# Projections of 512 tokens laid between expert sums: tasks at half turns instead of whole turns, eight branch products ahead of the sums instead of twelve

### What is the reference?

```python
D_MODEL = 1024; BRANCH_WIDTH = 512; P_HEADS = 8; P_NKEYS = 128; P_TOPK = 16; P_BLOCK = 128

def token_mixers(h, lp, S_a0, S_c0, latent):
    ...
    ga, gb, gc = jnp.split(jax.nn.sigmoid(pg), N_BRANCH, axis=-1)
    wb = lp['w_branch']
    merged = ga * (ya @ wb[0]) + gb * (yb @ wb[1]) + gc * (yc @ wb[2])
    return merged @ lp['w_out'], S_a, S_c

def peer_ffn(h, lp):
    ...
    def block(hb):
        q = (hb @ lp['p_wq']).reshape(P_BLOCK, P_HEADS, 2, P_KEY_DIM // 2)
        s1 = jnp.einsum('thd,nd->thn', q[:, :, 0], lp['p_key1'])
        s2 = jnp.einsum('thd,nd->thn', q[:, :, 1], lp['p_key2'])
        v1, i1 = lax.top_k(s1, P_TOPK)
        v2, i2 = lax.top_k(s2, P_TOPK)
        cand = (v1[..., :, None] + v2[..., None, :]).reshape(P_BLOCK, P_HEADS, P_TOPK * P_TOPK)
        sc, ci = lax.top_k(cand, P_TOPK)
        expert = ...
        gate = jax.nn.softmax(sc.astype(jnp.float32), axis=-1)
        act = jax.nn.gelu(jnp.einsum('td,thkd->thk', hb, u_tab[expert]))
        return jnp.einsum('thk,thkd->td', gate * act, v_tab[expert])
    return lax.map(block, h.reshape(-1, P_BLOCK, D)).reshape(B, T, D)

def trunk_layer(x, mod, lp, S_a0, S_c0, latent):
    ...
    x = x + g1 * mix
    h = rms_norm(x, lp['norm2']) * (1 + sc2) + sh2
    x = x + g2 * peer_ffn(h, lp)
```

### What does the change do?

The tasks get a place by half turn: TensorE does them after the fourth and after the eighth row of a turn, at most three branch products or two output or query products at a time. Eight branch products come ahead of the sums, sixteen in half turns 0 to 6, the eight output products in half turns 8 to 13, the sum of squares in 15, the queries in 18 to 23. VectorE and ScalarE follow one half turn later. The banks for the tasks are handed out in order of use, SyncE loads gates two weight pairs later in its order than it did, the norm's root has a buffer of its own, and the transposes, scores and routing of chunks 1 to 3 move to other turns. The amount of computation is the same.

```diff
@@ -2289,6 +2289,8 @@
 
 
 PAIRS = 3 * KD // 2
+GROUPS, GW, GRING = 1, 4 * P, 4
+LOADS = PAIRS + 2 * KD
 
 
 RING = 8
...
         diag = sb("diag", [P, RING, P])
         RINGW = 4
         w, mg = K.early_w, K.early_gate
-        part = sb("part", [P, 2, LS])
+        part = sb("part", [P, 2, GW])
         acc = sb("acc", [P, D])
-        sq_f, rstd_f = mg[:, 2:4].rearrange("p a t -> p (a t)").rearrange("p (k t) -> p k t", k=KD), mg[:, 1, 0:P]
+        sq_f, rstd_f = acc[:].rearrange("p (k t) -> p k t", k=KD), sb("rstd_f", [P, P])[:]
 
         hs_ = sb("hs", [P, KD, LS])
         y_tok = sb("y_tok", [P, D])
-        q_s = K.Y[:].rearrange("p b k t -> p (b k t)")[:, 0:KD * LS].rearrange("p (k t) -> p k t", k=KD)
+        h_tok1 = part[:].rearrange("p a t -> p (a t)")
+        rstd = sb("rstd", [P, GW])
+        q_s = K.Y[:].rearrange("p b k t -> p (b k) t")[:, 0:KD]
...
@@ -2370,44 +2373,91 @@
             return PART_AT.get((c, i + 1) if i + 1 < TURNS else (c + 1, 0))
 
         LAST = [slice(0, 2), slice(2, 4), slice(4, 6), slice(6, 7), slice(7, 8)]
-        EARLY = 12
-        AFTER = {t: [("branch", i) for i in range(EARLY + 4 * t, EARLY + 4 * t + 4)] for t in range(3)}
-        AFTER.update({3 + t: [("out", 2 * t), ("out", 2 * t + 1)] for t in range(4)})
-        AFTER[7] = [("sums", 0)]
-        AFTER.update({8 + t: [("q", 2 * t), ("q", 2 * t + 1)] for t in range(4)})
-        AFTER[12] = [("tok", 1), ("scores", 1)]
+        EARLY = 8
+        BRANCHES = 3 * KD
+        HALVES = 2 * TURNS
+        TASKS = {}
+
+        def plan(what, first, at):
+            c, h = at[0]
+            for x, n in enumerate(at[1]):
+                for _ in range(n):
+                    TASKS.setdefault((c + (h + x) // HALVES, (h + x) % HALVES), []).append((what, first))
+                    first += 1
+
+        plan("branch", EARLY, ((0, 0), [2, 2, 3, 2, 2, 3, 2]))
+        plan("out", 0, ((0, 8), [1, 1, 2] * 2))
+        plan("sums", 0, ((0, 15), [1]))
+        plan("q", 0, ((0, 18), [1, 1, 2] * 2))
+        plan("tok", 1, ((0, 24), [1]))
+        plan("scores", 1, ((0, 25), [1]))
+        plan("tok", 2, ((1, 4), [1]))
+        plan("scores", 2, ((1, 12), [1]))
+        plan("tok", 3, ((2, 5), [1]))
+        plan("scores", 3, ((2, 6), [1]))
         BY_VECTOR = (2, 6)
-        TILE = {"branch": 0, "out": 3 * KD, "sums": 4 * KD, "q": 4 * KD + 1}
+
+
+        USERS = [("scores", 0)] + [("branch", i) for i in range(EARLY)] + [
+            task for at in sorted(TASKS) for task in TASKS[at] if task[0] != "tok"] + [("scores", 4)]
+        since = lambda n: n - max(m for m in range(n) if USERS[m][0] == "scores") - 1
+        BANK = {task: since(n) % 4 for n, task in enumerate(USERS) if task[0] != "scores"}
...
 
         def tile(what, i):
-            return tiles[:, (TILE[what] + i) % 4]
+            return tiles[:, BANK[what, i], 0:GW]
+
...
-                    if n < PAIRS:
-                        ins = sp.dma_start(wpair(n), A["w_branch"][2 * n:2 * n + 2].rearrange("a p k n -> p a k n"))
-                    elif n < PAIRS + KD:
-                        ins = sp.dma_start(w[:, n % RINGW], A["w_out"][n - PAIRS])
+                    g, m = divmod(n - RINGW, LOADS)
+                    if m < PAIRS:
+                        sp.wait_ge(br_mm, BRANCHES * g + 2 * m + 2)
+                    elif m < PAIRS + KD:
+                        sp.wait_ge(out_mm, KD * g + m - PAIRS + 1)
                     else:
-                        ins = sp.dma_start(w[:, n % RINGW], A["p_wq"][n - PAIRS - KD])
+                        sp.wait_ge(q_mm, KD * g + m - PAIRS - KD + 1)
+                    m = n % LOADS
+                    if m < PAIRS:
+                        ins = sp.dma_start(wpair(n), A["w_branch"][2 * m:2 * m + 2].rearrange("a p k n -> p a k n"))
+                    elif m < PAIRS + KD:
+                        ins = sp.dma_start(w[:, n % RINGW], A["w_out"][m - PAIRS])
+                    else:
+                        ins = sp.dma_start(w[:, n % RINGW], A["p_wq"][m - PAIRS - KD])
                     ins.then_inc(w_in[n % RINGW], 16)
 
-                for n in range(2, PAIRS + 2 * KD):
-                    if n >= RINGW:
-                        weights(n)
-                    if n < PAIRS:
-                        for i in (2 * n, 2 * n + 1):
-                            sp.wait_ge(br_taken, i - 3)
-                            sp.dma_start(mg[:, i % 4], A["gate_scratch"][i][:, LP:T]).then_inc(g_in[i % 4], 16)
+                def gate(i):
+                    g, m = divmod(i, BRANCHES)
+                    sp.wait_ge(br_taken, i - GRING + 1)
+                    sp.dma_start(mg[:, i % GRING], A["gate_scratch"][m][:, tokens(g)]).then_inc(g_in[i % GRING], 16)
+
+                for g in range(GROUPS):
+                    for m in range(LOADS):
+                        if LOADS * g + m >= RINGW:
+                            weights(LOADS * g + m)
+                        if 2 <= m - GRING // 2 and 2 * m - GRING < BRANCHES:
+                            gate(2 * m - GRING)
+                            gate(2 * m - GRING + 1)
                 for c in range(NCH - 1):
                     sp.wait_ge(fin_scaled, c + 1)
                     o = slice(c * P, (c + 1) * P)
...
                 def task(what, i):
                     if what == "branch":
-                        m, b = MERGE_ORDER[i]
-                        weights(i // 2)
-                        free(what, i)
+                        g, j = divmod(i, BRANCHES)
+                        m, b = MERGE_ORDER[j]
+                        n = LOADS * g + j // 2
+                        weights(n)
+                        free((what, i))
...
@@ -2521,23 +2579,29 @@
                         scores(i)
 
                 def scores(c):
+                    free(("scores", c))
                     if c:
                         pe.wait_ge(s_taken, c)
-                    if c == 1:
-                        pe.wait_ge(q_taken, HEADS_P)
+                        pe.wait_ge(q_taken, KD)
                     for h in range(HEADS_P):
                         for a in range(2):
                             hp = slice(64 * a, 64 * a + 64)
-                            q = K.yT[h // 4][hp, h % 4, 0:P] if c == 0 else q_s[hp, h, (c - 1) * P:c * P]
-                            last = nc.tensor.matmul(ps_s[:, a, h], q, keys[hp, :], start=True, stop=True)
+                            last = nc.tensor.matmul(ps_s[:, a, h], q_s[hp, h, c * P:(c + 1) * P], keys[hp, :],
+                                                    start=True, stop=True)
                             last.then_inc(s_mm, 1)
 
-                def turn(c, i, first, y_of=None):
+                def tasks(c, h):
+                    for what, x in TASKS.get((c, h), []):
+                        task(what, x)
+
+                def turn(c, i, first, y_of=None, planned=True):
                     g = i + c * TURNS
                     for r in range(RING):
                         if r == RING // 2 and y_of is not None:
                             pe.wait_ge(y_taken, y_of + 1)
                             transposes(y_of, lambda k: y_tok[:, k * P:(k + 1) * P], t_done)
+                        if r == RING // 2 and planned:
+                            tasks(c, 2 * i)
                         if c == 0 and r in BY_VECTOR:
                             pe.wait_ge(acc_done, 1 + len(BY_VECTOR) * i + BY_VECTOR.index(r) + 1)
                             continue
...
@@ -2547,6 +2611,8 @@
                             last = nc.tensor.matmul(ps_y[:, c % 2, a], diag[:, r], rows[:, r, 1, a * 512:(a + 1) * 512],
                                                     start=(first and r == 0), stop=False, skip_group_check=True)
                         last.then_inc(v_used, 2 if c == 0 and r - 1 in BY_VECTOR else 1)
+                    if planned:
+                        tasks(c, 2 * i + 1)
 
                 def final_sums(c):
 
...
@@ -2564,24 +2630,24 @@
                     if c >= 2:
                         pe.wait_ge(fin_log, c - 1)
                     turn(c, 0, True, c - 1 if c else None)
-                    if 1 <= c < NCH - 1:
-                        scores(c + 1)
-                    if c == 0:
+                    if c < 2:
                         for i in range(TURNS):
                             if i:
-                                turn(0, i, False)
-                            for what, x in AFTER.get(i, []):
-                                task(what, x)
+                                turn(c, i, False)
+                            if c and i == 6:
+                                final_sums(c - 1)
                     else:
-                        for i in range(1, 3):
+                        if c == 3:
+                            scores(4)
+                        for i in range(1, 4):
                             turn(c, i, False)
-                        if c + 1 < NCH:
-                            task("tok", c + 1)
```

(132 more changed lines are left out.)

81 lines of the change are left out of this document (42 added, 39 removed).

### What does the profiler show before the change?

How to read it: one execution, slowest core, us unless ns; L and a number is a source line. 1 busy time by engine, 2 the same in 40 slices (tenths; PEclk the granted TensorE clock), 3 DMA queues, 4 the chain that set the end, 5 groups by cost and what they waited for, 6 DMA issues and landing times.

```text
span 3298.9 us, 44575 instructions
## 1 busy us (share of the span) xinstructions
PE 2776.8 (84%) x15826; PEld 1570.7 (48%) x15826; DVE 1857.8 (56%) x3916; ACT 898.6 (27%) x2325; POOL 901.3 (27%) x812
## 2 busy tenths in 40 slices
PE   7989999898999999888889977777777777777776
PEld 5746665666666666665333433322332233223322
DVE  1029977444333333234667578787667667765454
ACT  2013332014222222122223323333323332332233
POOL 0000000000000000000233344545455555555553
PEclk9999987899999999889899989999999999999999
DMA  5113220311111111065689899999999999999997
GB/s 221 45 48 104 100 78 15 100 47 48 33 33 33 33 33 33 16 233 224 253 350 360 338 393 399 420 420 420 399 419 420 421 414 417 416 420 412 421 416 317
DMA packets 139479, 801.75 MB, mean 243 GB/s; under 512 B 15559, under 2 KB 26567, under 8 KB 53928
## 3 DMA queue, kind: packets, MB, share of 16 engines
q0 software_dynamic: 92160, 671.13, 49.6%
q1 hardware_dynamic: 47144, 128.24, 11.4%
HBM read 785.42 MB, written 13.89 MB: 242 GB/s over the span
## 4 chain that ended last, share of the span: by engine, by line
DMA 26%; PE 11%; DVE 6%; issue 5%; ACT 2%; POOL 2%; POOLq 0%; ACTq 0%; DVEq 0%; SPq 0%; PEldq 0%
DMA pr_rows<-in_p_uv,pr_now 24%; PE pr_psy L2547 7%; DVE pr_rows L2875 4%; POOL pr_rows L2436 2%; PE pr_pss L2512 2%; PE pr_pss L2490 1%; DMA early<-in_w_branch 1%; PE pr_pss L2498 1%; ACT pr_diag L2650 1%; DMA early<-gate_scratch 1%; ACT pr_weight L2633 1%; ACT pr_act L2643 0%; DVE pr_acc L2887 0%; DVE pr_top_i L2792 0%; PE pr_pss L2505 0%
## 5 line engine op out<-in xcount | busy, mean ns | idle before, releaser
L2547 PE MATMUL pr_psy<-pr_rows,pr_diag 128*128 128x512 f32 x2432 | 1148.3, 619 | 352.3 <-ACT pr_diag L2650 341.5
L2436 POOL DMA_INDIRECT pr_rows<-in_p_uv,pr_now x640 | 807.7, 1262 | 885.8 <-PE pr_psy L2547 779.8
L2547 PEld LDWEIGHTS pr_psy<-pr_rows,pr_diag 128*128 128x128 f32 x2432 | 453.6, 195 | 1035.5 <-issue 597.5
L2875 DVE CUSTOM_DVE_ANT_0 pr_rows<-pr_rows,h_tok 128x1024 f32<-128x1024 f32 x376 | 457.5, 1225 | 319.8 <-DMA pr_rows<-in_p_uv,pr_now 316.1
L2875 DVE CUSTOM_DVE_ANT_0 pr_rows<-pr_rows,pr_part 128x1024 f32<-128x1024 f32 x256 | 311.8, 1225 | 151.1 <-DMA pr_rows<-in_p_uv,pr_now 147.5
L1806 POOL TENSOR_TENSOR yT<-rw_sys,rw_bmask 128x128 f32<-128x128 f32 x40 | 18.2, 455 | 1317.6 <-DVE rw_sys L1905 1317.6
L2643 ACT ACTIVATE pr_act<-pr_dot 128x2 f32<-128x2 f32 x316 | 64.1, 203 | 1067.0 <-DVEq L2881 1066.9
L1310 PE MATMUL rw_gate_ps<-hT,rw_gate_w 128*128 128x320 f32 x768 | 275.0, 481 | 2.8 <-ACT rw_gate L1299 2.8
L2650 ACT ACTIVATE pr_diag<-con,pr_weight 128x128 f32<-128x128 f32 x632 | 217.5, 391 | 0.2
L1310 PEld LDWEIGHTS rw_gate_ps<-hT,rw_gate_w 128*128 128x128 f32 x768 | 136.1, 198 | 59.7 <-issue 18.6
L2633 ACT ACTIVATE pr_weight<-pr_gate,pr_act 128x1 f32 (+1 forms) x640 | 153.6, 287 | 28.5
(11 more groups left out here) (441 smaller groups left out, 3375.1 us busy)
## 6 DMA issues: line engine op xcount, KB each, us to landing
hg_ada_w<-in_w_ada SPq DMA_DIRECT2D x16, 1024.0 KB, 5.1
rw_gate_w<-in_w_in SPq DMA_DIRECT2D x24, 512.0 KB, 4.2
pr_rows<-in_p_uv,pr_now POOLq DMA_INDIRECT x640, 12.6
st_ada_w<-in_w_ada SPq DMA_DIRECT2D x4, 2048.0 KB, 21.9
hg_w<-in_w_in SPq DMA_DIRECT2D x16, 512.0 KB, 3.7
rw_w<-in_w_in SPq DMA_DIRECT2D x15, 512.0 KB, 3.6
gate_scratch<-rw_gate SPq DMA_DIRECT2D x24, 320.0 KB, 4.2
mg_w<-in_w_branch SPq DMA_DIRECT2D x12, 512.0 KB, 9.1
```

Source lines behind the costliest of these rows:

```text
L2436: nc.gpsimd.indirect_dma_start(out=rows[:, r].rearrange("p u d -> p (u d)"), out_offset=None, in_=A["p_uv"], in_offset=bass.IndirectOffset ...
L2547: last = nc.tensor.matmul(ps_y[:, c % 2, a], diag[:, r], rows[:, r, 1, a * 512:(a + 1) * 512], start=(first and r == 0), stop=False, skip_ ...
L2875: nc.vector.tensor_tensor_reduce(out=rows[:, r, 0], in0=rows[:, r, 0], in1=h_tok[c % 2], scale=1.0, scalar=0.0, op0=ALU.mult, op1=ALU.add, ...
```

### How long did it take before?

| | us |
|---|---|
| median of 3 runs | 3296.95 |
| lowest, highest | 3292.49, 3298.91 |
| the profiled execution, its own time | 3300.63 |
| the profiled execution, its span | 3298.9 |

### What did the forecast say?

In chunk 0 DMA and TensorE were taken to lie close together, with only the DMA time idle there to save. The terms 25 - 14 - 20 + 12 + 9 gave 12 us faster: 3285 us, range 3258 to 3305.

### Did it help?

| | before | changed |
|---|---|---|
| median, us | 3294.82 | 3267.91 |
| lowest, highest, us | 3292.49, 3298.91 | 3265.59, 3269.77 |
| runs | 4 | 4 |

The account below looks back on a forecast made before the run.

Parts of the forecast that it names:

- The start gains 25 us: Start of chunk 0: no early weights queue behind first gathers; first dot at about 1552, not 1576.98: 25 us gained.
- Four products more in the turns cost 14 us.: In chunk 0, four branch products more go into the chunk, about 3.4 us each: 14 us lost.
- The two waits shorten by 12 us.: Chunk 0: waits of 20.45 us for gates and 15.66 us for weights become shorter: 12 us gained.
- Crowded turns give back 20 us, the spaced chain of the norm gains 9.: Chunk 0: crowded output and query turns lose 20 us; the chain from sum of squares to queries gains about 9 us.
- The strongest way to the other side: Chunk 0: gates 14, 16, 21, 23 asked for late; four waits up to 20 us, kernel about 3315 us; slower: 0.18.

### Why was the prediction right in direction and half the size?

The prediction was 3285 us, 12 us faster; the change made the kernel 27 us faster (3294.8 to 3267.9 us, ratio 0.9917, 0.9899 to 0.9934). The time lies inside its range of 3258 to 3305 us, but the sum of its terms was short by more than half. Positions below are counted from the stage's first score product, in one trace of each kernel; the "first gather" of a turn marks its beginning.

**The main cause** is that the half turns took ScalarE's long standstills for gates off the path. Each branch product needs a gate of 256 KB from HBM, there are four buffers, and a buffer is free only when VectorE has used the product of four places earlier. With four products at the end of every turn, and VectorE following one turn later, all four gates of a turn could be asked for only when ScalarE was already there to open them. SyncE's timeline of the kernel before, at the end of turn 1:

```profile
1620.02 0.92 SPq L2410 DMA_DIRECT2D early<-gate_scratch  x2
...
1623.63 0.58 SPq L2397 DMA_DIRECT2D early<-in_w_branch  x1
```
And ScalarE's, with the idle time ahead of each instruction in brackets (L2643 is the gelu of a pair of rows, L2686 opens a gate):

```profile
1616.90 0.20 ACT L2643 ACTIVATE pr_act<-pr_dot 128x2 f32<-128x2 f32 x1 [2.92 <-DVEq L2881]
...
1627.60 0.63 ACT L2686 ACTIVATE early<-early 128x512 f32<-128x512 f32 x1 [9.40 <-DMA early<-gate_scratch]
...
1630.78 0.63 ACT L2686 ACTIVATE early<-early 128x512 f32<-128x512 f32 x1 [2.55 <-DMA early<-gate_scratch]
...
1640.57 0.63 ACT L2686 ACTIVATE early<-early 128x512 f32<-128x512 f32 x1 [9.16 <-DMA early<-gate_scratch]
...
1643.74 0.63 ACT L2686 ACTIVATE early<-early 128x512 f32<-128x512 f32 x1 [2.54 <-DMA early<-gate_scratch]
```
The gates were asked for at 1620 to 1623.6 us. They landed between 1627 and 1643, as eight gathers were under way in the same DMA engines. The four waits sum to 23.7 us, and in them ScalarE makes no weights for the expert rows, so TensorE can take none; the next turn had 19.7 us more. The four gates and two weight pairs of that moment are 2.1 MB, the eight gathers 8.4 MB, and 10.5 MB at 420 GB/s are 25 us (an estimate from these rows). The DMA engines did move 398 GB/s from 1620 to 1645 us and 69 GB/s in the 5 us behind, and the last gate was there 20.45 us after it was asked for: it had to wait for most of what was asked for around it. The Trainium skill's page DMA: Bandwidth & Descriptors says, under Queues, rings and completion order, that a DMA engine goes round its queues packet by packet; the trace agrees so far as the gates landed among the gathers and not after all of them (the first gate at 1627.6 us, the gather of that turn's fourth row at 1633.7).

With half turns two or three products stand at each place and are taken half a turn later. ScalarE's visits in the changed kernel (L2756 opens a gate):

```profile
1599.28 0.63 ACT L2756 ACTIVATE early<-early 128x512 f32<-128x512 f32 x1 [10.25 <-DMA early<-gate_scratch]
...
1609.22 0.63 ACT L2756 ACTIVATE early<-early 128x512 f32<-128x512 f32 x1 [3.45 <-DMA early<-gate_scratch]
...
1624.12 0.63 ACT L2756 ACTIVATE early<-early 128x512 f32<-128x512 f32 x1 [6.47 <-DMA early<-gate_scratch]
...
1637.62 0.63 ACT L2756 ACTIVATE early<-early 128x512 f32<-128x512 f32 x1 [8.07 <-DMA early<-gate_scratch]
...
1640.32 0.63 ACT L2756 ACTIVATE early<-early 128x512 f32<-128x512 f32 x1 [2.07 <-DMA early<-gate_scratch]
...
1651.09 1.15 ACT L2756 ACTIVATE early<-early 128x512 f32<-128x512 f32 x2 [7.76 <-DMA early<-gate_scratch]
```
The waits are not much shorter in all. In chunk 0, before (engine, line, what it waited for: us in total, times, longest):

```profile
ACT early L2686 <- DMA early<-gate_scratch: 78.7, 13, 10.6
...
PE pr_pss L2490 <- DMA early<-in_w_branch: 20.4, 4, 9.1
```
And after:

```profile
ACT early L2756 <- DMA early<-gate_scratch: 65.1, 10, 12.4
```
Of these, 43.4 us lay in the turns before (the rest ahead of the first turn) and 38.1 us lie there after, with four more gates to open. But none of ScalarE's visits in the turns stands longer than 10.25 us, and TensorE has the products of a half turn (6.87 or 10.30 us) to do meanwhile. The first of the five waits, 10.25 us, is still on the chain; during the other four the chain runs through TensorE alone, from 1603.92 to 1657.37 us. From turn 1 to turn 8 TensorE was idle for 21.9 of 199.5 us before and for 6.7 of 191.3 us after, though it had four products more to do.

Two runs show that this is the cause. With the half turns and the same twelve early products as before, the kernel took 3269.4 us (ratio 0.9930) and began turn 8 of chunk 0 24.9 us earlier than before (239.2 us after the scores against 264.1), 4.9 of them at turn 1 and 20.0 in the turns, where its gate waits sum to 11.2 us. And the kernel before with nothing but eight gate buffers instead of four took 3269.1 us (ratio 0.9928) and began turn 8 at 238.4 us, 25.7 us earlier: its gate waits in the turns were gone. That run lost TensorE's waits for weights too, but these are the smaller part: the kernel before with only the loads reordered had no waits for weights left either, began turn 8 just 6.8 us earlier and took 3286.8 us (ratio 0.9988). The two remedies for the gates, less at once or asked for earlier, gain the same.

A part of the gain is TensorE's own speed, which falls when it is kept waiting. From turn 1 to turn 8 its 394 matmuls took 177.6 us at a mean granted clock of 0.94 before, and the same number took 170.1 us at 1.00 with half turns and twelve early products: 7.5 of the 20.0 us, the rest is less idle time. Right behind waits of 5.46 and 9.11 us for weights, sixteen branch matmuls took 9.77 and 9.61 us (clock 0.71 and 0.73 in windows of 10 us there, between its two levels of 1.2 and 2.4 GHz), and 7.03 us in the same turns without such a wait.

Point by point:

- **"The start gains 25 us"** (first dot at about 1552 us). Right in place, 1552.61 us; counted from the stage's first product it is 18.8 us, because the stage itself began 5.6 us earlier in this trace. So the hit is in part luck, and the term was too large. Of the 19.2 us by which turn 1 begins earlier, 14.3 come from the eight early products; with twelve of them and all else changed, 4.9 us are left.
- **"Four products more in the turns cost 14 us."** About right: the 14.3 us that the eight early products give at turn 1 have shrunk to 1.7 us at turn 13, so the four products cost 12.6 us. But with the start this had promised 11 us, and the mis-sized start left 1.7: with twelve early products and everything else changed, the kernel took 3269.4 us against 3267.9, which is within the noise. And eight early products in whole turns made the kernel slower (ratio 1.0031, 1.0012 to 1.0051) though turn 1 began 22.6 us earlier.
- **"The two waits shorten by 12 us."** Right in direction; this is the step that failed in size. With an equal number of early products the gain was 24.9 us by turn 8, which also holds the faster matmuls and the cost of the crowded output products. The prediction knew the waits by two pieces on the chain (20.45 us for gates and 15.66 us for weights) and expected two thirds of them to stay. It did not ask whether TensorE had work while ScalarE waited, which parts a wait that costs from one that does not (idle for 21.9 us before, 6.7 us after), nor what TensorE's clock loses by the waits. The order of the loads, which the prediction named beside the spreading, did not make the gain: undone alone it left the time at 3268.7 us (0.9929), done alone in the kernel before it gave 3286.8 us (0.9988, 0.9973 to 1.0003).
- **"Crowded turns give back 20 us, the spaced chain of the norm gains 9."** The price of a crowded turn was right: turns 10 to 13 take 86.6 us, 28.9 each, near the 28.6 us of the sum. The loss was put too high for the output products: turns 4 to 8 take 104.5 us after and 97.8 before, and of these 6.7 us two branch products, which lie behind the first gather of turn 4 only after the change, account for 6.9. From turn 8 to turn 13, where both kernels do the same work, the chain of the norm and the crowd together gained 2.5 us (131.3 to 128.8 us), where 9 less 10 had been predicted. With one query product moved out of the crowd, half a turn nearer the norm, the kernel took 3259.8 us (ratio 0.9892, 0.9866 to 0.9917), not clearly apart from the changed kernel; in its trace the free half turn was worth 3.5 us and the lesser crowd 7.6.
- **The strongest way to the other side** (four gate waits where two stood, 3315 us) did not come. Five visits in the turns do hold waits, among them those for the four gates that it named (14, 16, 21 and 23), but of 3.5 to 10.3 us each and not 20, and four of the five lie beside TensorE's products.

After chunk 0 nothing changed: the changed kernel's lead is 29.8 us at turn 13 and 29.5 us at turn 72 of 80, as the gathers alone set the pace there (DMA share 1.01).

What stays open: with the old load order put back alone, the turns of chunk 0 begin 3 to 9 us earlier in the trace than in the changed kernel, and the measured times (3268.7 and 3267.9 us) do not show it. At turn 72 the lead is 2.5 us, and the stage began 3.3 us later in that trace; differences of this size between single traces are not to be relied on. The new order of the banks, the norm's own buffer and the moved transposes and scores of later chunks were not tested alone. Nor was it tested whether a long block on TensorE costs anything by itself once no gate is waited for.

### What carries over to other kernels?

Ask of a ring not only how many buffers it has but when its next load can be asked for: if the consumer frees all of them in one visit and needs all in the same visit, each round holds a whole trip to memory, and beside a burst of large loads that trip can be nearly as long as the burst (here up to 20 us of 25). Either deepen the ring or spread the work, so that a load is asked for one step ahead; here both gave the same. Keeping TensorE supplied paid twice, in idle time and in its clock. When you move work between turns, compare only stretches that hold the same work, or a shift reads as a gain in one place and a loss in another.

### What did the runs show of the hardware that was not expected?

Small loads waited as long as large ones beside the gathers. The issues between 1500 and 1700 us in the kernel before (tile, engine, count, KB each, median us from issue to landing):

```profile
early<-gate_scratch SPq DMA_DIRECT2D x20, 256.0 KB, 10.1
...
pr_rows<-in_p_uv,pr_now POOLq DMA_INDIRECT x40, 9.8
```
A gate of 256 KB would take 0.6 us at 420 GB/s (an estimate); its median is 10.1 us, that of a gather of 1 MB is 9.8 us. The loads of the other queue neither went ahead of the gathers nor were left to the end.
